# Two stages of a two-layer encoder put in one block, and its weights laid out in contiguous pieces

### What does this kernel compute?

```
# layer A: latent attention, 16 heads of 128 + 64 (rotary), widths 2048; all float32
h = rmsnorm(x);  c_q, c_kv, k_r, gate = split(h @ w_in, [512, 512, 64, 2048])
q = rmsnorm(c_q) @ w_uq            # 16 heads x 192, normed per head, rope on the last 64
k_n, v = rmsnorm(c_kv) @ w_ukv     # 16 heads x (128 + 128), k_n normed per head
o = softmax(mask(q [k_n, k_r]^T)) v * silu(gate)
x = x + o @ w_o
# then one shared K/V, and layer B: sliding window of 128, 32 heads of 64, sinks
k, v = rmsnorm(x) @ w_kv
q, gate = split(rmsnorm(x) @ b_w_in, [2048, 2048])
x = x + (attend(q, k, v, sinks) * silu(gate)) @ b_w_o
```

### What does the change do?

Queries and LatentAttention no longer open a block each. Their `build` returns one function per engine, and one block runs, on each engine, the queries' function and then that of attention. Attention's tensors lie partly where those of the queries' stage lay, and waits on the queries' semaphores stand where the end of a block stood. Its weight stream has places of its own, on the right, where the queries' latents lay; its first two blocks are loaded after the last query slab, and the first is rounded and split in the last gate slab. All weights are brought on the host into the order of the blocks, so that a partition's share of a block is one piece: 4 KB (3 KB for w_uq, 4.5 KB for the latents). The second layer's first two blocks are loaded later than before, after the keys of heads 14 and 15 are turned.

```diff
-def features_first(dram):
-    return dram.rearrange("(k p) n -> p k n", p=P)
+def block(dram, n, rows):
+    return dram[n].rearrange("p (k n) -> p k n", k=rows)
...
     def start_load(self, sp, n):
-        sp.dma_start(self.raw[:, n % self.depth, 0:self.size(n)].rearrange("p (k n) -> p k n", k=self.blocks[n].shape[1]),
-                     self.blocks[n]).then_inc(self.loaded[n % self.depth], 16)
+        sp.dma_start(self.raw[:, n % self.depth, 0:self.size(n)], flat(self.blocks[n])).then_inc(self.loaded[n % self.depth], 16)
...
 # Queries, ScalarE (and the same with ws.rest on VectorE)
                 for n, (s, kind, i, k, kt) in enumerate(plan):
                     ws.round(act, n + AHEAD)
+                if n == len(plan) - 2:
+                    following.ws.round(act, 0)
...
 # LatentAttention
-        w = features_first(io["a_w_ukv"])
-        self.ws = WeightStream(nc, "kv_w", keep["ring"], [w[:, :, h * KVW:(h + 1) * KVW] for h in range(HEADS)], 2, early=2)
+        self.ws = WeightStream(nc, "kv_w", None, [block(io["ukv_blocks"], h, KR) for h in range(HEADS)], 2)
...
+        def sync(sp):
+            sp.wait_ge(queries.ws.used, queries.queries_end)
+            for h in range(2):
+                ws.load(sp, h)
+            sp.wait_ge(queries.ws.used, len(queries.plan))
                 sp.dma_start(k_gain[:, :], io["kn_gain"]).then_inc(gain_loaded, 16)
-                for h in range(HEADS):
+            for h in range(2, HEADS):
                     ws.load(sp, h)
-                following.ws.load_early(sp, ws)
+            for n in range(2):
+                sp.wait_ge(t_full, use["k", HEADS - 2 + n, 1] + 1)
+                following.ws.start_load(sp, n)
...
 # TensorE: score, project, turn_keys; VectorE: take_output
+                if a == 0:
+                    pe.wait_ge(queries.gate_added, queries.gates)
...
+                if k == 0 and t == 0:
+                    pe.wait_ge(queries.q_split, 2 * HEADS // 2 - 2)
...
+                if n == 0 and half == 0:
+                    pe.wait_ge(queries.q_split, HEADS)
...
+                if a == 0:
+                    dve.wait_ge(queries.gate_made, queries.gates)
...
-                ws.round(act, 0)
...
-                ws.rest(dve, 0)
...
 # encoder
-        with nc.cleanup_on_exit():
-            queries.build(nc, attention)
-        with nc.cleanup_on_exit():
-            attention.build(nc, second)
+        with nc.cleanup_on_exit(), ExitStack() as banks:
+            attention.place(nc, nc.alloc_semaphore)
+            with ExitStack() as ctx:
+                of_queries = queries.build(nc, ctx, attention)
+            of_attention = attention.build(nc, banks, queries, second)
+            with nc.Block() as block:
+                @block.sync
+                def _(sp):
+                    for part in (of_queries, of_attention):
+                        part[0](sp)
...
 # on the host
+    def blocks(w, *columns, rows=PER_BLOCK):
+        tiled = lambda part: part.reshape(-1, rows, P, part.shape[1]).transpose(0, 2, 1, 3).reshape(-1, P, rows * part.shape[1])
+        return np.concatenate([tiled(w[:, first:first + width]) for first, width in columns])
```

More of the change, by code:

```diff
@@ L533, in __init__ @@
         self.plan, blocks = [], []
-        for s, (kind, i, w, col, width) in enumerate(self.slabs):
-            kt = w.shape[1]
+        for s, (kind, i, w, first, kt) in enumerate(self.slabs):
             for k in range(0, kt, PER_BLOCK):
                 self.plan.append((s, kind, i, k, kt))
-                blocks.append(w[:, k:k + PER_BLOCK, col:col + width])
+                blocks.append(block(w, first + k // PER_BLOCK, PER_BLOCK))
         self.ws = WeightStream(nc, "query_w", keep["ring"], blocks, 6, early=2)
@@ new lines, in build @@
+        sb = lambda n, s, d=F32: ctx.enter_context(nc.sbuf_tensor(f"q_{n}", s, d))
+        sem = lambda n: nc.alloc_semaphore(f"q_{n}")
+        ws.place(sb, sem)
+        ident, qn_hi, qn_lo, qr_both, qr_seen, gate = (
+            keep[n] for n in ("ident", "qn_hi", "qn_lo", "qr_both", "qr_seen", "gate"))
+        ends = lambda n: plan[n][3] + PER_BLOCK == plan[n][4]
+        end_of = {plan[n][0]: n + 1 for n in range(len(plan))}
+        AHEAD = 4
+        x_gain = keep["x_gain"]
+        x_both = sb("x_both", [P, KD, 2, LIVE], F32R)
@@ new lines, in build @@
+        q_squares = sb("squares", [P, 2, SLABW])
+        c_raw = flat(q_squares[:, :, :]).rearrange("p (f n) -> p f n", f=SUB)
+        r_head = sb("r_head", [P, TRIPLE, 2, 2, 2])
+        by_cos, by_sin = (sb(n, [P, 2, 2, ROPE]) for n in ("by_cos", "by_sin"))
+        c_squares = sb("c_squares", [P, SUB, LIVE])
+        cq_hi, cq_lo = sb("cq_hi", [P, KR, LIVE], F32R), sb("cq_lo", [P, KR, LIVE], F32R)
+        banks = ctx.enter_context(nc.psum_tensor("q_banks", [P, 8, BANK], F32))
+        consts_loaded = sem("consts_loaded")
@@ new lines, in build @@
+        CONSTS, MADE = 5, 5
+        OWN_COLS, HALO_COLS = slice(CHUNK, LIVE), slice(0, CHUNK)
+        tiles = ((0, P), (1, CHUNK))
+        kinds = ((0, NOPE), (NOPE, QW))
+        beside = {}
+        at = lambda n, what, i: beside.setdefault(n, []).append((what, i))
+        at(end_of[0] - 5, "x_sum", 0)
+        at(end_of[0] + 1, "totals", 0)
+        at(end_of[0] + 2, "mean", 0)
+        at(end_of[0] + 3, "root", 0)
+        at(end_of[0] + 4, "q_totals", 0)
+        at(end_of[0] + 5, "q_mean", 0)
@@ new lines, in build @@
+        at(end_of[0] + 6, "q_root", 0)
+        for s, (kind, i, _, _, _) in enumerate(slabs):
+            if kind == "q":
+                at(end_of[s] + 1, "sum", i)
+                at(end_of[s] + 2, "norm", i)
+                gate_at = next(end_of[z - 1] for z in range(s, len(slabs)) if slabs[z][0] == "gate")
+                at(gate_at + ((3, 5, 7) if i + TRIPLE < PAIRS_A + 1 else (4, 6))[i % TRIPLE], "turn", i)
+            elif kind == "gate":
+                at(min(end_of[s], len(plan) - 1), "scale", i)
+                at(min(end_of[s] + 1, len(plan) - 1), "silu", i)
@@ new lines, in bank, with turn_bank, last_below @@
+        def bank(kind, i):
+            return banks[:, 0:SUB, :] if kind == "gate" else banks[:, SUB:, :] if kind == "c" else banks[:, turn_bank(i):turn_bank(i) + 2, :]
+        def turn_bank(i):
+            return SUB + i % 2 * 2
+        def last_below(i, end):
+            return max((m for m in range(end) if m % 2 == i % 2), default=-1)
+        def sync(sp):
+            for n in range(PARTS):
+                ws.load(sp, n)
+            for to, name in ((rank_gain, "q_rank_gain"), (nope_gain, "qn_gain"), (rope_gain, "qr_row")):
+                sp.dma_start(to[:, :], io[name]).then_inc(consts_loaded, 16)
+            for to, name in ((cos, "cos_live"), (sin, "sin_live")):
+                sp.dma_start(to[:, :, :], io[name]).then_inc(consts_loaded, 16)
+            for n in range(PARTS, len(plan)):
+                ws.load(sp, n)
@@ new lines, in tensor, with totals, turn @@
+        def tensor(pe):
+            def totals(sums, bank):
+                nc.tensor.matmul(banks[:, bank, 0:1], sums[:, OWN_COLS], ones[:, 0:1], start=True, stop=True,
+                                 skip_group_check=True)
+                return nc.tensor.matmul(banks[:, bank, 1:2], sums[:, 0:P], ones[:, 0:1], start=False, stop=True,
+                                        skip_group_check=True)
+            def turn(i):
+                pe.wait_ge(q_rotated, 2 * i + 2)
+                pe.wait_ge(n_normed, 2 * i + 2)
+                pe.wait_ge(q_copied, 2 * last_below(i, min((i // TRIPLE + 1) * TRIPLE, PAIRS_A)) + 2)
+                if i >= 2:
+                    pe.wait_ge(q_split, 2 * i - 2)
+                for rope, (a, b) in enumerate(kinds):
+                    for y in range(2):
+                        for t in (1, 0):
+                            first = y * (BANK // 2) + (CHUNK if t == 0 else 0)
+                            last = nc.tensor.transpose(banks[0:b - a, turn_bank(i) + rope, first:first + P],
+                                                       q_rows[:, i % TRIPLE, t, y * QW + a:y * QW + b], ident[:, :])
+                    last.then_inc(q_turned, 1)
+            for n, (s, kind, i, k, kt) in enumerate(plan):
+                ws.wait_split(pe, n)
+                out = bank(kind, i)
+                if k == 0 and kind == "gate" and i >= 1:
+                    pe.wait_ge(gate_added, i)
+                if k == 0 and kind == "q":
+                    if i == 0:
+                        pe.wait_ge(c_split, SUB)
+                        pe.wait_ge(rq_ready, 1)
+                    if i >= 2:
+                        pe.wait_ge(q_copied, 2 * i - 2)
+                    turned = last_below(i, i // TRIPLE * TRIPLE)
+                    if turned >= 0:
+                        pe.wait_ge(q_split, 2 * turned + 2)
+                for kk in range(k, k + PER_BLOCK):
+                    if kind == "q":
+                        for t, rows in tiles:
```

(209 more changed lines are left out.)

1044 lines of the change are left out of this document (389 added, 655 removed).

### What did one profiled run look like?

One profiled execution on the slowest core, in us unless ns is written; L12 is line 12 of the kernel. 1 busy time (PEld: TensorE's weight loads), 2 busy tenths in 40 slices (PEclk: granted clock), 3 DMA queues, 4 the chain that ended last, 5 costly groups with the idle time before them and its releaser, 6 DMA issues. The chain is left out here.

```text
span 993.8 us, 14382 instructions; the slowest of 8 cores (975.0 to 993.8 us)
## 1 busy us (share of the span) xinstructions
PE 887.2 (89%) x5610; PEld 811.0 (82%) x5610; DVE 603.9 (61%) x871; ACT 533.6 (54%) x1097; POOL 289.5 (29%) x384
## 2 busy tenths in 40 slices
PE   5989959989896999999999999968999977878897
PEld 4989949878786999999999999748999855756675
DVE  3444259757673356555655556554687478978865
ACT  4665456546353465555555555533555467665653
POOL 0001040185953523333224333200121134532300
PEclk9889979978887999999999999996888999998989
DMA  8884157655451100001000001007776687876795
GB/s 216 232 281 145 55 189 200 172 166 152 131 152 44 43 22 22 22 22 38 28 23 22 22 22 43 22 0 242 229 228 195 184 270 241 262 238 220 236 279 204
DMA packets 73362, 137.06 MB, mean 138 GB/s; under 512 B 7888, under 2 KB 20624, under 8 KB 71504
## 3 DMA queue, kind: packets, MB, share of 16 engines
q1 hardware_dynamic: 73296, 136.16, 44.6%
HBM read 135.09 MB, written 1.05 MB: 137 GB/s over the span
## 5 line engine op out<-in xcount | busy, mean ns | idle before, releaser
L130 DVE TENSOR_TENSOR sl_second_w_lo<-ring,sl_second_w_hi 128x1024 fp32r<-128x1024 f32 x136 | 175.1, 1298 | 80.2 <-ACT sl_second_w_hi L123 78.3
L123 ACT ACTIVATE sl_second_w_hi<-ring 128x1024 fp32r<-128x1024 f32 x136 | 142.4, 1056 | 105.3 <-DMA ring<-in_b_w_in 35.2
L142 PE MATMUL la_kv<-la_kv_w_hi,c_hi 128*128 128x256 f32 x512 | 149.5, 292 | 7.0 <-DVE la_kv_w_lo L130 7.0
L144 PE MATMUL la_kv<-la_kv_w_hi,c_lo 128*128 128x256 f32 x512 | 144.9, 283 | 0.0
L143 PE MATMUL la_kv<-la_kv_w_lo,c_hi 128*128 128x256 f32 x512 | 144.7, 283 | 0.0
L152 PE MATMUL q_banks<-q_x_both,q_query_w_hi 128*128 128x384 f32 x320 | 104.1, 392 | 13.6 <-DVE q_query_w_lo L130 7.3
L142 PEld LDWEIGHTS la_kv<-la_kv_w_hi,c_hi 128*128 128x128 f32 x512 | 97.6, 191 | 7.3 <-DVE la_kv_w_lo L130 7.3
L143 PEld LDWEIGHTS la_kv<-la_kv_w_lo,c_hi 128*128 128x128 f32 x512 | 97.8, 191 | 0.0
L144 PEld LDWEIGHTS la_kv<-la_kv_w_hi,c_lo 128*128 128x128 f32 x512 | 97.5, 191 | 0.0
L152 PE MATMUL sl_banks<-qn,sl_second_w_hi 128*128 128x384 f32 x256 | 85.3, 403 | 8.6 <-DVE sl_second_w_lo L130 8.6
L142 PE MATMUL kl_banks<-kl_latent_w_hi,kl_x_hi 128*128 128x288 f32 x256 | 80.1, 313 | 12.6 <-DVE kl_latent_w_lo L441 11.7
(11 more groups left out here) (254 smaller groups left out, 2302.6 us busy)
## 6 DMA issues: line engine op xcount, KB each, us to landing
ring<-in_b_w_in SPq DMA_DIRECT2D x64, 512.0 KB, 6.5
ring<-in_a_w_in SPq DMA_DIRECT2D x40, 512.0 KB, 4.7
ring<-in_a_w_o SPq DMA_DIRECT2D x32, 512.0 KB, 5.0
ring<-in_b_w_o SPq DMA_DIRECT2D x32, 512.0 KB, 6.2
ring<-in_x_rows SPq DMA_DIRECT2D x8, 1024.0 KB, 5.6
ring<-in_a_w_ukv SPq DMA_DIRECT2D x16, 512.0 KB, 3.7
x_place<-in_x_tiles SPq DMA_DIRECT2D x6, 1024.0 KB, 6.8
ring<-in_a_w_uq SPq DMA_DIRECT2D x16, 384.0 KB, 3.4
```

The source lines that it names most:

```text
L123: self.nc.scalar.activation(hi, raw, ACT.Copy).then_inc(self.hi_made, 1)
L130: self.nc.vector.tensor_tensor(lo, raw, hi.bitcast(F32), ALU.subtract).then_inc(self.lo_made, 1)
L142: nc.tensor.matmul(to, a_hi, b_hi, start=clear, stop=False, skip_group_check=True)
L144: return nc.tensor.matmul(to, a_lo, b_hi, start=False, stop=last, skip_group_check=True)
```

### How fast was the old version?

| | us |
|---|---|
| median of 3 runs | 992.39 (990.61 to 992.65) |
| profiled execution, its own time | 996.57 |
| its span, slowest core (1) | 993.8 |
| spans of the 8 cores | 975.0 to 993.8 |
| PE / DVE / ACT / POOL busy | 887.2 / 603.9 / 533.6 / 289.5 |
| DMA: packets, mean size | 73,362, 137.06 MB in all |
| landing of a 512 KB block, median: a_w_o / b_w_in / b_w_o | 5.0 / 6.5 / 6.2 |

### Faster or slower?

Faster: a run takes 1.1% less time than it did.

| | before | after |
|---|---|---|
| median of 4 runs each, same chip | 992.52 us (990.61 to 993.46) | 981.18 us (977.17 to 982.77) |
| ratio after / before | | 0.989, 95% interval 0.9854 to 0.9927 |
| profiled execution, its own time | 996.57 us | 977.17 us |
| its span, slowest core | 993.8 us | 974.0 us |
| spans of the 8 cores | 975.0 to 993.8 us | 960.6 to 974.0 us |

What follows compares the result with a forecast made beforehand. It took TensorE's path to bound the hand-over and VectorE to pace 800 to 940 us. Taking 9.2 us (hand-over) and 2 us (transfers) off 992.4 gave 981.2 us, predicted as 981, 8 times in 10 between 973 and 986.

Steps and rivals of the forecast that it cites:

- TensorE's wait of 7.0 us and its 2.2 us at the lower clock vanish: Hand-over from queries to latent attention: the 7.02 us wait and about 2.2 us of slow start after it would go.
- All this lies on TensorE's path, so I take off 9.2 us: Hand-over: attention keeps TensorE busy without a pause, so 7.0 + 2.2 = 9.2 us would come off the kernel's time.
- The shape of the transfers gives 2 us, since bytes per busy engine time hardly depend on the piece: Weight loads: 4 KB pieces instead of 2 KB would take off an estimated 2 us; rates were 310 to 316 GB/s.
- VectorE sets the pace from 800 to 940 us, so only the last 54 us gain: Second layer: VectorE is busy 118.6 of 140 us; gain expected only in the last 54 us, where TensorE idles 11 us.
- The forecast's strongest way to a slower end: Second layer: larger pieces land later with many in flight, and the ring of seven gives back some 15 us, for 998 us.

### Why the total was right and its parts were not

The kernel takes 11.3 us less (981.18 against 992.52; ratio 0.989). The forecast was 981 us, from 9.2 us at the hand-over between the stages and 2 us from the layout of the weights. The total came true by luck: two errors of about equal size cancelled. Measured separately, the merged block with its early rounding gives 4.9 us (1.7 to 8.1) and the layout 6.5 us (3.9 to 9.1). The main cause of the outcome is thus both parts about equally: the wait and slow start of TensorE at the hand-over, less what the merge costs elsewhere, and sooner weights in the second layer. The gain at the hand-over comes from rounding early, which the merged block makes possible. With the blocks merged and contiguous weights but the rounding in its old place, the ratio is 0.9933, and with contiguous weights alone 0.9934.

**"TensorE's wait of 7.0 us and its 2.2 us at the lower clock vanish": right, the second a little smaller.** In the changed kernel the first projection of attention follows at once, at 0.12 us a step instead of 0.21. The first head's part, where the 2.2 us were to be saved, is 1.5 to 1.8 us shorter (18.4 us against 19.9 and 20.2 from the first projection to the split of the next but one block of weights). With the rounding put back to its old place, in one block, TensorE waited 6.05 us: nearly all of the wait was ScalarE's and VectorE's work queued behind the last gate, and the end of the block only 1.0 us.

**"All this lies on TensorE's path, so I take off 9.2 us": the step that failed.** The local gain is real, but about 2.5 us are paid back on the same path. First, the early split (the rounded weights' rest, taken by a subtraction) runs on VectorE while GpSimd rotates the last pair of query heads. GpSimd's multiply takes 1.30 us instead of 0.32, and TensorE's turn of that pair waits for it. The last gate slab (eight weight blocks) takes 31.8 to 32.0 us in the four executions with the early split and 30.6 to 31.2 in the four without, some 1.0 us. The Trainium skill, "SBUF — State Buffer", section "Who interferes with whom", says that a VectorE instruction with two inputs in SBUF contends with a GpSimd instruction that reads SBUF, and that the shared port pair is an exclusive lock. The trace agrees: VectorE's subtraction, begun at 299.07 us, ends at 300.60, and GpSimd's multiply, begun at 299.47, at 300.77. The subtraction is not undisturbed either: it takes 1.53 us instead of 1.23, while another GpSimd multiply runs from 299.19 to 299.51. Second, the merge moved attention's tensors, and in the steady state a head takes 21.10 us instead of 20.98. Between the fourth and the last of the 16 weight splits that adds up to 1.4 us, and by the same step over all 16 heads it is 1.9. The kernel before with only attention's tensors moved shows 21.10 as well, so this is shown. The 0.12 us lie wholly in the key/value projections (11.04 us a head instead of 10.93, all other products 10.04 in both); which tensor's place does it is not shown. From the first product of the queries to that of the second layer the kernel before takes 527.3 us and the one with the layout alone 526.8; the four profiled executions of merged kernels with early rounding take 520.6 to 521.3. Between the means that is 6.1 us net, where 9.2 were forecast. The 4.9 us of the timed runs agree within their interval.

**"The shape of the transfers gives 2 us, since bytes per busy engine time hardly depend on the piece": mis-sized, by a wrong comparison.** Where the pieces lie counted, and the forecast had no term for it. With blocks contiguous but still in 2 KB pieces, on one chip, the ratio to before was 0.9911 (0.9893 to 0.9929) against 0.995 (0.9918 to 0.9983) for strided blocks in the same pieces: 3.8 us from the place, with intervals that overlap a little. I had compared 8 KB pieces of one stage with 2 KB pieces of another. At equal work, the first 48 blocks of the second layer, transfers move per full share of the DMA engines, over all cores, 302 and 304 GB/s with strided blocks, 311 with contiguous ones in 2 KB pieces and 317 in 4 KB pieces. The second layer falls from 310.1 us (merged block, strided) to 306.8 (contiguous, 2 KB pieces) and to 305.1 and 305.2 (contiguous, 4 KB) on one chip, from 311.3 to 306.2 on another, from 316.8 to 309.7 on the first: 5 to 7 us with 4 KB pieces. The key latents' stage ends about 1 us sooner too. The Trainium skill, "DMA: Bandwidth & Descriptors", section "Latency and other measured facts", reports lower rates at row pitches of megabytes and names laying tiles out contiguously as a way out. The pitches of the large matrices here are 8 to 16 KB, so those figures aren't tested by any run here; the gain measured here goes the way of its advice.

**"VectorE sets the pace from 800 to 940 us, so only the last 54 us gain": right in part.** In the 56 blocks where VectorE sets the pace the layout gives 1.0 us of 124, and in the last blocks, where I looked for it, 1.2 of 49. What I missed is the second queries' slab just before, eight blocks that took 17.0 us strided and 15.1 contiguous. ScalarE waits there for loads (7.7 us of 18.0 on one core strided, 4.9 of 15.7 contiguous), and the window's bias tables are loaded in between. VectorE's splits follow ScalarE's, and TensorE idles for 5.3 us strided and 4.1 contiguous on average. On the one core it is 6.0 and 3.8 us, and for 4.8 and 3.2 of them TensorE waits until VectorE, behind its splits, takes the turned keys out of a bank. The page of before shows TensorE busy for only 7 tenths of that slice, and I had asked nothing of it.

**The forecast's strongest way to a slower end**, larger pieces landing later: not seen. The median landing in the second layer is 5.1 us, against 5.0 to 6.5 for its three large matrices before.

What stays open: how a gain of 3 to 5% in bytes per busy time becomes 5 us of 311 spread over the layer; whether pieces of 4 KB add to the place (ratios of 0.9875 and 0.989 against 0.9911 with 2 KB, intervals overlapping, and second layers of 305.1 and 305.2 us against 306.8, one execution each); and which tensor's place costs the 0.12 us a head. They were not tried.

### What carries over to other kernels?

A wait at a hand-over is a sum of queued work; read it instruction by instruction (here 6 of 7 us were the last gate's arithmetic and the rounding behind it), and before moving a piece of it forward, see which engine it will then hold up. Taking the end of a block away gives little by itself (1.0 us here), if the same work stays queued behind it. When two changes travel together, time each alone: a total that comes out as forecast says nothing of its parts. Where a load paces even a few slabs, try a contiguous place in memory before larger pieces, and compare rates only at the same work.

### What did the runs show that I had not expected?

- Where tensors lie in the on-chip memory changed a steady loop on TensorE: 21.10 against 20.98 us a head, in each of the five kernels with the moved tensors. All of it lies in the projections, whose weights' parts are among the moved tensors (11.04 against 10.93 us a head, mean of the cores).
- A VectorE subtraction of 1.2 us, put beside a GpSimd multiply of 0.32 us, made the one 1.53 and the other 1.30 us long, on every core. TensorE's wait behind them was 0 to 2.6 us, 0.9 on average, against 0.25 without.
- The clock level at the end of attention differs by core and by execution, between 0.75 and 1.00 over its last 20 us, in every kernel; it moves a single core's attention by up to 3 us, more than the 2 us at stake at its start, so stage lengths were compared as means over the cores.
